# Mixture-of-experts stage: weight blocks stationary in plain f32, six capacities, in place of split f32 with the rows stationary

### What is the reference?

```python
N_EXPERTS, TOP_K, D_FF = 32, 4, D_MODEL      # D_MODEL = 1024
    def run_block(args):
        tok, g, e = args
        gu = t_pad[tok] @ w_up[e] + b_up[e]                       # 1024 -> 2048
        a = jnp.minimum(gu[:, :D_FF], SWIGLU_LIMIT)
        u = jnp.clip(gu[:, D_FF:], -SWIGLU_LIMIT, SWIGLU_LIMIT)
        y = ((u + 1.0) * a * jax.nn.sigmoid(SWIGLU_ALPHA * a)) @ w_down[e] + b_down[e]   # 1024 -> 1024
        return (y * g[:, None]).astype(t.dtype)
```

### What does the change do?

All experts are computed in plain f32 and in one form. A weight block of 128 x 128 is the stationary operand, and the gathered rows, turned, move through it: `slots` columns, with 112, 96, 80, 72, 64 or 128 slots by the rank of the expert's load. The hidden values come out already turned, so they are not turned again; the result comes out turned, is copied out of the accumulation banks, and TensorE turns it back to rows. The rounded copies, their remainders and the buffers for them go. The down weights are laid out in memory in another order. The number of bytes of weights is the same.

```diff
+GROUP = (96, 64, 80, 72)
+BEFORE, BEHIND = 3, 4
+WIDE_AT = 2 + len(GROUP) * BEFORE
+CAP = (112, 112) + GROUP * BEFORE + (P,) + GROUP * BEHIND + (64,)
...
-                    order = [(k, *y) for k in range(4) for y in three]
...
-                        r = mm(bank[:, c, :], a[:, 4 * h + k, :], w[:, k, :], start=False, stop=h == 1 and i == 11)
...
+            def bias_rows(c, slots):
+                for j in range(4):
+                    a = 512 * c + P * j
+                    mm(bank[:, c, j * slots:(j + 1) * slots], bias_of[:, a:a + P], picked[:, 0:slots], start=j == 0, stop=False)
+
+            def half_chunk(n, c, h, slots, x):
+                pe.wait_ge(piece_in[2 * c + h], 16 * n + (32 if c < 4 else 16))
+                w = ring[:, half_of(c, h)].rearrange("p (k n) -> p k n", k=4)
+                for k in range(4):
+                    for j in range(4):
+                        r = mm(bank[:, c, j * slots:(j + 1) * slots], w[:, k, j * P:(j + 1) * P], x[:, 4 * h + k, 0:slots],
+                               start=c >= 4 and h + k + j == 0, stop=h + k + j == 7)
+                r.then_inc(S["half_used"], 1)
...
+            def up(n, slots):
+                pe.wait_ge(S["sig_ready"], 2 * n)
+                pe.wait_ge(S["up_read"], 2 * n)
                 pe.wait_ge(S["pick_set"], n + 1)
                 for c in range(4):
+                    bias_rows(c, slots)
+                pe.wait_ge(S["xt_ready"], n + 1)
+                for c in range(4):
+                    for h in range(2):
+                        half_chunk(n, c, h, slots, XT)
+
+            def down(n, slots, last_half=None):
+                for c in (4, 5):
+                    for h in range(2):
+                        if c == 4:
+                            pe.wait_ge(S["h_ready"], 2 * n + h + 1)
...
+                        half_chunk(n, c, h, slots, hidden(slots))
+
+            def turn_result(n, slots):
+                for b in range(2):
+                    pe.wait_ge(S["yt_ready"], 2 * n + b + 1)
+                    for k in range(4):
+                        a = (4 * b + k) * slots
+                        m = P if k == 0 and slots == P // 2 else slots
+                        r = pe.transpose(bank[0:m, 6 + b, k * P:(k + 1) * P], YT[:, a:a + m], ident[:, :])
+                    r.then_inc(S["y_turned"], 1)
+
+            def block_of(n, b, slots, following):
+                up(n, slots)
+                if following:
+                    pe.wait_ge(S["y_scaled"], n + 1)
+                    turn_rows(n + 1, 1 - b, following)
+                down(n, slots)
+                if following:
+                    pe.wait_ge(S["xt_ready"], n + 2)
+                turn_result(n, slots)
...
-            def high_half(n, c, h, after_few=False):
...
-                fn(WH[(2 * c + h) % 6], ring[:, half_of(c, h)], ACT.Copy).then_inc(S["wh_ready"], 1)
...
-            def low_half(b, c, h):
-                dve.wait_ge(S["wh_ready"], 12 * b + 2 * c + h + 1)
-                v.tensor_tensor(ring_r[:, half_of(c, h)], ring[:, half_of(c, h)], WHf[(2 * c + h) % 6], ALU.subtract)\
-                    .then_inc(S["wl_ready"], 1)
...
+            def result_part(n, slots, b):
+                dve.wait_ge(S["half_used"], 12 * n + 2 * b + 10)
+                v.tensor_copy(YT[:, 4 * b * slots:4 * (b + 1) * slots], bank[:, 4 + b, 0:4 * slots]).then_inc(S["yt_ready"], 1)
...
-    down = x["exp_w_down"][0].reshape(NE, 2, 4, P, D).transpose(0, 1, 3, 2, 4)
+    down = x["exp_w_down"][0].reshape(NE, KD, P, 2, 512).transpose(0, 3, 2, 1, 4)
```

More of the change, by code:

```diff
@@ L196, in build @@
         eslot = [0, 1, 2, 4, 3, 5]
-        ebase = [16 * loads[s] for s in eslot]
         def chunk(name, n=1):
@@ L338, in build @@
         GX = [slab[:, b * D:(b + 1) * D] for b in (0, 1)]
[L339 to L342, removed]
+        XT = slab[:, 2 * D:3 * D].rearrange("p (k t) -> p k t", k=KD)
+        HT, YT = [slab[:, b * D:(b + 1) * D] for b in (3, 4)]
         YR = [slab[:, (6 + b) * D:(7 + b) * D] for b in (0, 1)]
@@ L383, in build @@
         blk_in = [sem(f"blk_in{b}") for b in range(4)]
-        x_in, wtok_in = ([sem(f"{n}{c}") for c in range(4)] for n in ("x_in", "wtok_in"))
+        piece_in = [sem(f"piece_in{i}") for i in range(12)]
+        x_in, wtok_in = piece_in[0:4], piece_in[4:8]
         ring_in = [sem(f"ring_in{i}") for i in range(NSLOT)]
@@ L418, in input_pair, with hidden @@
             return {KD - 2: 0, KD - 1: 1}.get(m, 3)
+        def hidden(slots):
+            return HT[:, 0:KD * slots].rearrange("p (k t) -> p k t", k=KD)
         def half_of(c, h):
@@ L633, in expert, with groups @@
                         expert_half(e, c, h)
[L635 to L639, removed]
+            def groups(count, first):
+                with sp.Fori(0, count) as t:
+                    for i in range(len(GROUP)):
+                        expert(4 * t + (first + i), 48 * t + 12 * (first + i - 1))
+            groups(BEFORE, 2)
+            expert(WIDE_AT, 12 * (WIDE_AT - 1))
+            groups(BEHIND, WIDE_AT + 1)
+            expert(NE - 1, 12 * (NE - 2))
             most = sp.value_load(ovf[0:1, 1:2].bitcast(I32), min_val=0, max_val=NT + P)
@@ L1295, in turn_rows @@
                 for k in range(KD):
-                    r = pe.transpose(bank[:, 6 + k // 4, (k % 4) * P:(k % 4 + 1) * P], GX[par][:, k * P:(k + 1) * P], ident[:, :])
+                    m = P if k == 0 and slots == P // 2 else slots
+                    r = pe.transpose(bank[:, 6 + k // 4, (k % 4) * P:(k % 4) * P + m], GX[b][0:m, k * P:(k + 1) * P], ident[0:m, 0:m])
                 r.then_inc(S["x_turned"], 1)
[L1299 to L1331, removed]
+            def bias_rows(c, slots):
+                for j in range(4):
+                    a = 512 * c + P * j
+                    mm(bank[:, c, j * slots:(j + 1) * slots], bias_of[:, a:a + P], picked[:, 0:slots], start=j == 0, stop=False)
@@ L1332, in up_chunk, with up_first @@
+            def up_first():
+                pe.wait_ge(S["pick_set"], 1)
+                pe.wait_ge(S["xt_ready"], 1)
+                for c in range(4):
                     if c >= 2:
                         pe.wait_ge(*((S["ovf_ready"], 1), (S["y0_ready"], 2 * RT - 2))[c - 2])
[L1334 to L1343, removed]
-                    order = [(k, *y) for k in range(4) for y in three]
[L1345 to L1349, removed]
-                        r = mm(bank[:, c, :], a[:, 4 * h + k, :], w[:, k, :], start=False, stop=h == 1 and i == 11)
-                    r.then_inc(S["half_used"], 1)
-                    if last_biases and h == 0:
@@ L1353, in up_chunk @@
+                    bias_rows(c, CAP[0])
+                    half_chunk(0, c, 0, CAP[0], XT)
+                    if c == 0:
                         down_bias(RT - 2, 1)
@@ L1355, in up_chunk @@
                         down_bias(RT - 1, 1)
[L1357 to L1374, removed]
-                        expert_order()
[L1376 to L1387, removed]
-                down_half(n, b, 5, 0)
-                if last_biases:
-                    slots_turned()
-                down_half(n, b, 5, 1)
@@ L1393, in few_bias @@
-            def few_bias(c):
-                for h in range(2):
-                    a = 512 * c + 256 * h
-                    mm(bank[FEW * h:FEW * h + FEW, c, 0:256], picked[:, 0:FEW], bias_of[:, a:a + 256], start=True, stop=False)
-            def few_up(n, c):
-                pe.wait_ge(ring_in[eslot[c]], 32 * n + (32 + ebase[c]))
-                w = ring[:, eslot[c] * SLOT:(eslot[c] + 1) * SLOT].rearrange("p (k n) -> p k n", k=KD)
-                for k in range(KD):
-                    for h in range(2):
-                        r = mm(bank[FEW * h:FEW * h + FEW, c, 0:256], XF[:, k, :], w[:, k, 256 * h:256 * h + 256],
-                               start=False, stop=k == KD - 1)
-                    if k % 4 == 3:
-                        r.then_inc(S["half_used"], 1)
@@ L1408, in few_hidden @@
-            def few_hidden(n, part):
-                pe.wait_ge(S["h_ready"], 2 * n + part + 1)
-                for f in (2 * part, 2 * part + 1):
-                    r = pe.transpose(bank[:, 5, f * P:(f + 1) * P], UU[0][:, f * P:(f + 1) * P], ident[:, :])
-                r.then_inc(S["h_turned"], 1)
-            def few_down(c, ks):
-                w = ring[:, eslot[c] * SLOT:(eslot[c] + 1) * SLOT].rearrange("p (k n) -> p k n", k=4)
-                for k in ks:
-                    for y in range(2):
-                        r = mm(bank[FEW * y:FEW * y + FEW, 4, :], HF[:, 2 * (c - 4) + k % 2, k // 2, :], w[:, k, y * 512:(y + 1) * 512],
-                               start=c == 4 and k == 0, stop=c == 5 and k == 3)
-                return r
@@ L1422, in few_block @@
-            def few_block(n, par):
+                    half_chunk(0, c, 1, CAP[0], XT)
+                    if c == 0:
+                        expert_order()
+            def up(n, slots):
```

(217 more changed lines are left out.)

176 lines of the change are left out of this document (24 added, 152 removed).

### What does the profiler show before the change?

One profiled execution on the slowest core, in us unless ns is written; L12 is line 12 of the kernel. 1 busy time (PEld: TensorE's weight loads), 2 busy tenths in 40 slices (PEclk: granted clock), 3 DMA queues, 4 the chain that ended last, 5 costly groups with the idle time before them and its releaser, 6 DMA issues.

```text
span 1731.7 us, 27748 instructions
## 1 busy us (share of the span) xinstructions
PE 1665.8 (96%) x10106; PEld 1295.3 (75%) x10106; DVE 1137.0 (66%) x1555; ACT 888.9 (51%) x1019; POOL 217.4 (13%) x260
## 2 busy tenths in 40 slices
PE   7999999999998999999999999999989999999998
PEld 4899988798777777767677686767768676776765
DVE  6866785655356868949385684939477593938661
ACT  5245655533423446647274664728375573727461
POOL 0022000003331033110001001001000101100100
PEclk9999999999999999999999999999999999999999
DMA  5063233114437329999999999999999999999996
GB/s 219 30 215 120 84 123 101 46 62 134 140 107 261 104 71 403 348 396 402 398 405 378 409 386 398 394 399 399 384 410 383 400 397 403 395 395 409 381 399 231
DMA packets 100436, 498.74 MB, mean 288 GB/s; under 512 B 16350, under 2 KB 33846, under 8 KB 49648
## 3 DMA queue, kind: packets, MB, share of 16 engines
q1 hardware_dynamic: 84288, 458.39, 67.3%
q0 software_dynamic: 15920, 38.71, 7.9%
q10 hardware_dynamic: 144, 0.55, 0.1%
HBM read 488.10 MB, written 25.35 MB: 297 GB/s over the span
## 4 chain that ended last, share of the span: by engine, by line
PE 73%; DMA 14%; DVE 7%; issue 3%; ACT 2%; POOL 0%; ACTq 0%; SPq 0%; DVEq 0%; POOLq 0%
DMA ring<-in_w_exp 13%; PE bank L1350 13%; PE bank L1367 12%; PE bank L1403 9%; PE bank L795 7%; PE bank L695 5%; PE bank L850 5%; PE bank L1418 4%; PE bank L722 3%; PE bank L1114 2%; DVE ring_rounded L2631 1%; PE bank L662 1%; PE bank L863 1%; PE bank L884 1%; PE bank L872 1%
## 5 line engine op out<-in xcount | busy, mean ns | idle before, releaser
L2631 DVE TENSOR_TENSOR ring_rounded<-ring,wide_rounded 128x2048 fp32r<-128x2048 f32 x126 | 283.7, 2285 | 21.5 <-ACT wide_rounded L1846 21.3
L1846 ACT ACTIVATE wide_rounded<-ring 128x2048 fp32r<-128x2048 f32 x126 | 236.6, 1912 | 86.4 <-DMA ring<-in_w_exp 72.6
L1350 PE MATMUL bank<-ring_rounded,slab_rounded 128*128 128x512 f32 x672 | 264.3, 394 | 0.0
L1350 PE MATMUL bank<-xn_rounded,slab_rounded 128*128 128x512 f32 x672 | 224.9, 407 | 1.2 <-DVE ring_rounded L2631 0.8
L2631 DVE TENSOR_TENSOR ring_rounded<-ring,xn_rounded 128x2048 fp32r<-128x2048 f32 x84 | 190.2, 2285 | 20.6 <-ACT xn_rounded L1846 19.2
L1367 PE MATMUL bank<-wide_rounded,slab_rounded 128*128 128x512 f32 x504 | 172.4, 403 | 9.3 <-DVE slab_rounded L2726 8.9
L1846 ACT ACTIVATE xn_rounded<-ring 128x2048 fp32r<-128x2048 f32 x84 | 159.5, 1909 | 22.8 <-DMA ring<-in_w_exp 19.3
L2772 DVE TENSOR_SCALAR slab<-bank 128x256 f32<-128x256 f32 x22 | 9.3, 424 | 237.6 <-PE bank L1403 237.6
L1350 PE MATMUL bank<-wide_rounded,slab_rounded 128*128 128x512 f32 x504 | 159.0, 390 | 0.0
L1403 PE MATMUL bank<-ring,slab 128*64 128x256 f32 x1408 | 156.2, 380 | 0.0
L1350 PEld LDWEIGHTS bank<-xn_rounded,slab_rounded 128*128 128x128 f32 x672 | 130.0, 193 | 33.5 <-ACT xn_rounded L1846 3.4
(11 more groups left out here) (553 smaller groups left out, 2988.2 us busy)
## 6 DMA issues: line engine op xcount, KB each, us to landing
ring<-in_w_exp SPq DMA_DIRECT2D x384, 1024.0 KB, 14.0
ring<-in_w_blk SPq DMA_DIRECT2D x40, 512.0 KB, 3.3
slab<-in_w_tok SPq DMA_DIRECT2D x4, 1304.0 KB, 15.0
ring<-in_w SPq DMA_DIRECT2D x8, 512.0 KB, 3.3
ring<-in_w_out SPq DMA_DIRECT2D x2, 2048.0 KB, 15.5
xn<-in_xT SPq DMA_DIRECT2D x4, 520.0 KB, 7.9
ring<-in_k_cmp SPq DMA_DIRECT2D x32, 64.0 KB, 3.5
ring<-in_k_cmp POOLq DMA_DIRECT2D x32, 64.0 KB, 2.6
```

Source lines behind the costliest of these rows:

```text
L1350: r = mm(bank[:, c, :], a[:, 4 * h + k, :], w[:, k, :], start=False, stop=h == 1 and i == 11)
L1846: fn(WH[(2 * c + h) % 6], ring[:, half_of(c, h)], ACT.Copy).then_inc(S["wh_ready"], 1)
L2631: v.tensor_tensor(ring_r[:, half_of(c, h)], ring[:, half_of(c, h)], WHf[(2 * c + h) % 6], ALU.subtract)\
```

### How long did it take before?

| | |
|---|---|
| time, median of 3 (us) | 1734.67 (1732.14 to 1742.68) |
| span of the profiled execution (us) | 1731.7 |
| TensorE matmuls, busy | 1665.8 us, 96% |
| weight loads on TensorE, busy | 1295.3 us, 75% |
| VectorE, busy | 1137.0 us, 66% |
| ScalarE, busy | 888.9 us, 51% |
| moved by DMA | 498.74 MB |

### Faster or slower?

Run time went up by 26.1%.

The changed kernel takes 2184.78 us (median of four, 2184.04 to 2187.4) against 1733.41 us beside it: a ratio of 1.261, 95% interval 1.2585 to 1.2634. It is 26% slower.

The account below looks back on a forecast made before the run. TensorE's stationary weight loads were taken to bound the experts: 46.5 us each, 1,490 us for 32, beginning at about 675 us, plus some 15 us, gave 2,185 us, range 2,130 to 2,260 us; slower by over 1%: 0.93.

Parts of the forecast that it names:

- two rows of the attention stage: Trace rows with 128 by 128 stationary, 64 moving at 0.112 us, and 64 stationary, 128 moving at 0.055 us per matmul.
- What was freed: Splitting work taken off ScalarE and VectorE; the prediction claimed neither engine was the limit.
- the other row: Trace row with 128 by 128 stationary and 64 moving columns: 24 matmuls in 2.84 us, 0.112 us apart.
- its terms (43, 2.5 and 0.5 us): Per expert on TensorE: 384 matmuls 43 us, bias rows and 16 transposes about 2.5 us, waits 0.5 us.
- the last rows and the first block: Some 15 us added to the experts' time for the last rows and the wider first block.
- idle for a third: In the experts' stage, the DMA engines were forecast to idle a third of the time.

### Why was the prediction right?

**The main cause.** Each block of 128 by 128 f32 weights is loaded as the stationary operand twice, once for each of the two matmuls that a plain f32 product is made of (12,288 loads for 6,144 blocks), and a load of 128 columns takes 0.112 us, at least as long as the 64 to 128 rows that move through it (112 rows set the pace at 0.100 us where only 64 columns were loaded). An expert has 192 blocks: 384 x 0.112 = 43 us on TensorE, where the kernel before had taken about 33 us for a wide expert and 21 us for a narrow one and the loads by DMA need 32. With 96 of the 128 columns loaded, the price of one matmul fell from 0.1125 to 0.0885 us, the same for 64, 72 and 80 rows; with 64 columns it was 0.062 us at 64 rows. With one matmul and one load per block, on 16-bit values, the kernel took 1727.32 us and waited for the DMA at 394 GB/s. So neither DMA nor another engine stands behind the 451 us. The loads of stationary weights stand behind nearly 400 of them; the other 52 went with TensorE's loop written out, and are told below.

The Trainium skill, "TensorE: Matmul & The Clock Gate", section "LDWEIGHTS (loading the stationary operand)", puts a load at its columns / 1.2 in nanoseconds, which gives, as an estimate, 107, 80 and 53 ns for 128, 96 and 64 columns. The trace comes near it: 112 and 88 ns at 128 and 96, and at most 62 at 64, where the moving rows share in it.

**The moving rows do not count, and the six capacities save nothing.** The prediction had taken this from two rows of the attention stage. It held: 64, 72, 80, 112 and 128 rows all cost 0.1125 to 0.114 us a matmul, and 96 rows did so too once the pauses told below were gone (303.2/2688 = 0.113). With all capacities set to 128, 58% more rows, the products took 1394.9 us in place of 1398.1, and the kernel 2204.82 us in place of 2184.78.

**What was freed was not the limit.** VectorE's busy time fell from 1137.0 to 544.8 us, ScalarE's from 888.9 to 391.2, with no gain; as predicted.

**One row was misread.** The prediction took the 0.055 us of matmuls with 64 stationary columns and 128 moving ones as the price of loading 64 columns. With 64-column halves that alternate, the price followed the moving rows, 0.031 us for 64 and 0.056 for 128: that row was paced by its moving side. The conclusion was right all the same, because the other row, 128 columns with 64 moving at 0.112 us, was paced by the load.

**Terms of the sum were off and cancelled.** An expert was put at 46.5 us, though its terms (43, 2.5 and 0.5 us) make 46.0. Away from the pauses experts took 45.1 to 45.8 us, about 45.4 on the mean: the products as forecast, and 2.2 to 2.9 us for bias rows, transposes and waits. (Of these, eight transposes were read as 0.8 us; their row, 20.7 us for 160, gives 1.0.) That is some 35 us too much over 32 experts. The experts began at 669.5 us and not at 675, the last rows and the first block took about 10 us and not 15, and 675 + 1,488 + 15 is 2,178, which was written as near 2,185: some 17 us more. On the other side the prediction had nothing for TensorE's loop. In five of its seven passes, those that begin with a jump back, TensorE stood still for about 6 us, in two of them for 1.5 and 2.5 us more, 34.5 us in all, and ran at a lower granted clock behind it; with the loops written out the kernel took 2132.44 us, 52.3 us less. That the total came out within a microsecond of 2,185 is luck by that much.

The Trainium skill, "Runtime: NRT & Kernel Launch", section "Instruction fetch mechanics", says that a taken branch whose target is out of the fetched window breaks the sequential prefetch and stalls the engine. The trace agrees with it: pauses of up to 6.1 us where TensorE jumps back to the start of a pass, none at the two passes entered from the code ahead, and none in the straight code. That the fetch itself is the cause was not measured apart.

A loop alone does not bring the pause. The kernel before has one on TensorE too, nine passes of three experts, and from 690 us on no wait of TensorE's matmuls named "issue" is longer than 0.3 us there. Its pass is shorter: as an estimate from the counts in 100 us, about 1,000 matmuls and loads, against some 3,300 in a pass of the changed kernel. The DMA queue that the page calls "instruction" moved 0.82 MB before and 2.51 MB after, for all engines together, and 2.34 MB with the loops written out. This fits a short pass that is loaded once and a long one that is loaded again each time; no run here varied the length of a pass.

**The DMA engines were not idle for a third.** They moved 286 GB/s, 72% of the rate before, but their busy share was 0.88. Here the share of busy time said less of the room that was left than the rate did.

### What carries over to other kernels?

Before weights are made the stationary operand, compare the load of a block with the rows that move through it: for plain f32 here a block of 128 columns cost 0.112 us for each of its two matmuls, whatever the rows up to 128, so smaller capacities bought nothing. Look for rows of the same form elsewhere in the trace, and ask of each which of its two sides set its pace; one with few stationary and many moving columns says nothing of the load. Where TensorE is the limit, look for pauses where a long loop jumps back to its start: those of five passes cost 52 us here.

### What did the runs show that had not been expected?

Two halves of 64 stationary columns that alternate between the lower and the upper output partitions ran at 0.031 us a matmul with 64 moving rows; 64 columns always in the same place took 0.062 us. So loads and moving rows of the two halves go side by side. A whole block with 64 rows would, as an estimate from this, take four such matmuls, 0.125 us in place of 0.225; at 128 rows there would be no gain (4 x 0.056). A kernel that computes whole blocks in this way was not run.

The pause where the loop jumps back costs more than its own length: behind 34.5 us of pauses came some 18 us of slower work, with the granted clock at 0.61 in the 8 us that hold one pause and 0.75 in the 8 us behind it.
